# Decode steps of a hybrid decoder layer on half-array tiles, with value blocks spread through DRAM

**Profiler page.** The page is one execution under the profiler, slowest core; times in us unless marked ns, Lnnn a source line. Parts: engine busy times, 40 slices in busy tenths (PEclk is TensorE's granted clock), DMA queues, the critical chain, the costliest instruction groups (busy, mean ns, idle before and its releaser), DMA issues.

```text
span 2130.8 us, 31954 instructions
## 1 busy us (share of the span) xinstructions
PE 1996.9 (94%) x13986; PEld 1859.1 (87%) x13986; DVE 899.7 (42%) x1268; ACT 595.6 (28%) x835; POOL 672.1 (32%) x322
## 2 busy tenths in 40 slices
PE   7999998699899999999999989977999999999996
PEld 7997775599599999999999968757977999999996
DVE  5627776432424320332345567744333433113324
ACT  4114521132333221222321263212323322122221
POOL 2333012333033434333433310134320333343432
PEclk9999899799999999999999999988999999999998
DMA  5422223534322222222253222235252222222221
GB/s 189 133 90 71 92 67 137 189 140 174 124 70 80 80 81 91 87 80 86 84 182 123 80 91 79 94 129 233 80 198 90 70 90 80 80 91 88 80 84 70
DMA packets 65122, 226.55 MB, mean 106 GB/s; under 512 B 11044, under 2 KB 13768, under 8 KB 62808
## 3 DMA queue, kind: packets, MB, share of 16 engines
q1 hardware_dynamic: 64984, 224.52, 30.2%
HBM read 207.19 MB, written 13.76 MB: 104 GB/s over the span
## 4 chain that ended last, share of the span: by engine, by line
PE 89%; DVE 7%; ACT 2%; issue 1%; POOL 1%; DMA 0%; DVEq 0%; ACTq 0%; SPq 0%
PE PS L597 87%; DVE CY L1561 1%; DVE XL L1393 1%; DVE CY L1562 1%; POOL VB L274 1%; PE PS L809 1%; ACT XH L1071 1%; ACT V L1071 0%; PE PS L862 0%; DVE VB L274 0%; DVE RS L1403 0%; DVE S L1988 0%; ACT PX L1071 0%; DVE GT L1576 0%; DVE CY L1556 0%
## 5 line engine op out<-in xcount | busy, mean ns | idle before, releaser
L1035 POOL TENSOR_TENSOR WL<-RAW,WH 128x1024 fp32r<-128x1024 f32 (+1 forms) x244 | 596.8, 2446 | 1111.4 <-ACT WH L1071 1111.4
L597 PE MATMUL PS<-XH,WH 128*128 128x288 f32 x2880 | 623.0, 298 | 31.1 <-DVE XL L1393 15.8
L597 PE MATMUL PS<-XL,WH 128*128 128x288 f32 x2880 | 618.7, 296 | 0.0
L597 PE MATMUL PS<-XH,WL 128*128 128x288 f32 x2880 | 618.4, 297 | 0.0
L1071 ACT ACTIVATE WH<-RAW 128x1024 fp32r<-128x1024 f32 x244 | 258.8, 1060 | 1014.4 <-PE PS L597 1007.2
L597 PEld LDWEIGHTS PS<-XH,WH 128*128 128x128 f32 x2880 | 466.5, 190 | 36.1 <-issue 16.6
L597 PEld LDWEIGHTS PS<-XH,WL 128*128 128x128 f32 x2880 | 466.0, 189 | 0.0
L597 PEld LDWEIGHTS PS<-XL,WH 128*128 128x128 f32 x2880 | 465.9, 189 | 0.0
L597 PE MATMUL PS<-HH,WH 128*128 128x288 f32 x704 | 151.1, 296 | 3.6 <-DVE FT L2056 3.6
L597 PE MATMUL PS<-HL,WH 128*128 128x288 f32 x704 | 150.8, 296 | 0.0
L597 PE MATMUL PS<-HH,WL 128*128 128x288 f32 x704 | 150.7, 296 | 0.0
(11 more groups left out here) (249 smaller groups left out, 2198.2 us busy)
## 6 DMA issues: line engine op xcount, KB each, us to landing
RAW<-in_w_gu SPq DMA_DIRECT2D x88, 512.0 KB, 3.2
RAW<-in_w_dn SPq DMA_DIRECT2D x48, 512.0 KB, 3.2
RAW<-in_w_in SPq DMA_DIRECT2D x44, 512.0 KB, 3.5
KV<-in_cache_k SPq DMA_DIRECT2D x32, 512.0 KB, 7.2
KV<-in_cache_v SPq DMA_DIRECT2D x32, 512.0 KB, 5.0
MW<-in_w_xk SPq DMA_DIRECT2D x16, 512.0 KB, 4.2
RAW<-in_w_v SPq DMA_DIRECT2D x16, 512.0 KB, 3.3
RAW<-in_w_out SPq DMA_DIRECT2D x16, 512.0 KB, 5.5
```

Source lines behind the costliest of these rows:

```text
L597: return nc.tensor.matmul(out, lhsT=lhsT, rhs=rhs, start=start, stop=stop)
L1035: nc.gpsimd.tensor_tensor(WL[:, s, w], RAW[:, r, w], WH[:, s, w].bitcast(f32), ALU.subtract).then_inc(split_done.sem, 1)
```

**Old kernel.**

- time, median of 3 runs: 2133.6 us (2132.2 to 2134.27)
- profiled execution: time / span: 2132.61 us / 2130.8 us
- mean granted TensorE clock: 0.973 of full speed
- TensorE (PE) busy: 1996.9 us (94%)
- VectorE (DVE) busy: 899.7 us (42%)
- ScalarE (ACT) busy: 595.6 us (28%)
- GpSimd (POOL) busy: 672.1 us (32%)
- chain that ended last: PE 89%, DVE 7%, ACT 2%, POOL 1%

**Reference program.**

```python
def layer(x, pos, mem_k, mem_v, state, lw):
    ...
    mix, new_state = mixing(rmsnorm(x, g_mix), pos, state, w_in, w_ga2, b_ga, conv_w, conv_b,
                            b_i, b_f, g_ret, g_gla, g_mlstm, w_out)
    x = x + mix
    x = x + cross_attn(rmsnorm(x, g_xattn), mem_k, mem_v, w_xq, w_xo)
    x = x + swiglu(rmsnorm(x, g_ffn), w_gate, w_up, w_down)
    return x, new_state

def retention(q, k, v, S0):     # 6 heads; GLA (6 heads) and mLSTM (4 heads) have the same shape
    ...
    def step(S, inp):
        qc, kc, vc = inp
        s = jnp.einsum('bhid,bhjd->bhij', qc, kc) * decay
        o = jnp.einsum('bhij,bhjv->bhiv', s, vc) + jnp.einsum('bhid,bhdv->bhiv', qc, S) * q_decay
        S = S * chunk_decay + jnp.einsum('bhjd,bhjv->bhdv', kc * k_decay, vc)
        return S, o
```

**Patch.** The states stay in their plain layout (SC, SCG, SCM) and are used on 64-row halves of the array, with outputs for 32 columns at a time, so that an output tile has 128 partitions (two heads of a pair by 64 tokens) and half the columns. The sample's values are written to a zeroed DRAM tensor (16 small stores a layer) and read back as the spread blocks VB (8 loads of 256 KB a layer). PSUM banks of the sample steps are apart, so that scores and keys no longer wait for the state updates before them. The output product's first two blocks are begun with features 0 to 5 before the last step is gated. In `next_norm` a block of XH is rewritten as soon as the last output block has read it (`x_read`), and half of XL is made before the last block is added. ScalarE evacuates the first half of the values before the gates' sigmoids instead of after them. The load of XT moves behind the first step's outputs.

```diff
+                def own_values_out(b):
+                    r = slice(DEC_S * b, DEC_S * b + DEC_S)
+                    sp.dma_start(diag.ap()[r, 0:12, b, :],
+                                 V[r, NC, 0:768].rearrange("t (h v) -> t h v", h=12)).then_inc(diag_stored.sem, 16)
+                    sp.dma_start(diag.ap()[r, 12:16, b, :],
+                                 V[r, NC, 768:VW].rearrange("t (h v) -> t h v", h=4)[:, :, 0:64]).then_inc(diag_stored.sem, 16)
+
+                def own_values_in(pair, slot):
+                    sp.dma_start(VB[slot][:, :, :, :], diag.ap()[:, 2 * pair:2 * pair + 2, :, :]).then_inc(vb_loaded.sem, 16)
...
+                        own_values_out(n - 6)
 
                 sp.wait_ge(g_ready.sem, g_ready.at(l, 1))
+                sp.dma_start(SC[:, :, :, :], t["sc"][l, :, 0:3]).then_inc(sc_loaded.sem, 16)
                 sp.wait_ge(mb_done.sem, mb_done.at(l, 9))
-                sp.dma_start(SC[:, :, :, :], t["sc"][l, :, 0:3]).then_inc(sc_loaded.sem, 16)
-                sp.dma_start(SBD[:, :, :, :], t["sbd"][l, :, 0:3]).then_inc(sbd_loaded.sem, 16)
-                sp.wait_ge(pre_sub.sem, pre_sub.at(l, 4))
+                sp.wait_ge(diag_stored.sem, diag_stored.at(l, 256))
+                sp.dma_start(SCG[:, :, :, :], t["sc"][l, :, 3:6]).then_inc(scg_loaded.sem, 16)
+                own_values_in(0, 0)
+                sp.wait_ge(ma_done.sem, ma_done.at(l, 12))
+                own_values_in(1, 1)
+                own_values_in(2, 2)
+                sp.wait_ge(mb_done.sem, mb_done.at(l, 12))
                 sp.dma_start(SCM[:, :, :, :], t["scm"][l]).then_inc(scm_loaded.sem, 16)
                 sp.wait_ge(mv_out.sem, mv_out.at(l, 2))
...
-                sp.dma_start(XT[:, :, :], t["x"] if l == 0 else o["y"]).then_inc(xt_loaded.sem, 16)
...
                 sp.wait_ge(mb_done.sem, mb_done.at(l, 13))
-                sp.dma_start(SBD[:, :, :, :], t["sbd"][l, :, 3:6]).then_inc(sbd_loaded.sem, 16)
+                for p in range(3):
+                    own_values_in(3 + p, p)
+                sp.dma_start(XT[:, :, :], t["x"] if l == 0 else o["y"]).then_inc(xt_loaded.sem, 16)
                 sp.wait_ge(st_done.sem, st_done.at(l, 13))
                 sp.dma_start(o["s_st"][l, :, 0:3], SC[:, :, :, :]).then_inc(sc_stored.sem, 16)
-                sp.wait_ge(sc_stored.sem, sc_stored.at(l, 16))
-                sp.dma_start(SC[:, :, :, :], t["sc"][l, :, 3:6]).then_inc(sc_loaded.sem, 16)
                 sp.wait_ge(mb_done.sem, mb_done.at(l, 14))
-                sp.dma_start(SBDM[:, :, :, :], t["sbdm"][l]).then_inc(sbd_loaded.sem, 16)
+                own_values_in(6, 0)
+                own_values_in(7, 1)
+                units("out", "w_out", 3, 5)
                 sp.wait_ge(st_done.sem, st_done.at(l, 14))
-                sp.dma_start(o["s_st"][l, :, 3:6], SC[:, :, :, :]).then_inc(sc_stored.sem, 16)
+                sp.dma_start(o["s_st"][l, :, 3:6], SCG[:, :, :, :]).then_inc(sc_stored.sem, 16)
                 sp.wait_ge(st_done.sem, st_done.at(l, 15))
                 sp.dma_start(o["s_stm"][l], SCM[:, :, :, :]).then_inc(sc_stored.sem, 16)
...
                 sp.wait_ge(gated.sem, gated.at(l, len(STEPS)))
+                units("out", "w_out", 5, 6)
+                sp.wait_ge(sc_stored.sem, sc_stored.at(l, 48))
                 cache(4, 10)
-                units("out", "w_out", 3, 5)
...
                             last = three(outs, wh, wl, hi, lo, k == 0, k == KB - 1)
+                            if stage in ("out", "xo") and b == KB - 1 and k < KB - 1:
+                                last.then_inc(x_read.sem, 1)
                         last.then_inc(unit_done.sem, 1)
...
                     if s >= 2:
-                        if STEPS[s - 2][0] < NC:
-                            pe.wait_ge(oc_ready.sem, oc_ready.at(l, s - 1))
-                        else:
-                            pe.wait_ge(st_done.sem, st_done.at(l, s - 1))
+                        pe.wait_ge(oc_ready.sem, oc_ready.at(l, min(s - 1, 12)))
...
-                    if s >= 2:
+                    if 2 <= s < 3 * NC + 2:
                         pe.wait_ge(st_done.sem, st_done.at(l, s - 1))
+                    kb, at = key_place(s)
...
-                        o2 = bank(ob, 2 * W * p, 2 * W)[0:L]
-                        if c < NC:
-                            mm(o2, QI[:, p0 + p, t0:t0 + L], ST[:, p0 + p, 0:2 * W], True, False)
-                        else:
-                            for b in range(DEC_B):
-                                sbd = SBDM[:, p, b, :] if grp == 2 else SBD[:, p, b, :]
-                                mm(o2, QB[:, p, 64 * b:64 * b + 64], sbd, b == 0, False)
+                        mm(bank(ob, 2 * W * p, 2 * W), QI[:, p0 + p, t0:t0 + L], ST[:, p0 + p, 0:2 * W], True, False)
...
+                def own_outputs(s):
+
+                    grp = STEPS[s][1]
+                    p0, n = GROUPS[grp]
+                    ob, par = output_bank(s), s % 2
+                    W = 65 if grp == 2 else 64
+                    state = (SC, SCG, SCM)[grp]
+                    loaded = (sc_loaded, scg_loaded, scm_loaded)[grp]
+                    pe.wait_ge(gated.sem, gated.at(l, s - 2))
+                    pe.wait_ge(qb_ready.sem, qb_ready.at(l, grp + 1))
+                    pe.wait_ge(loaded.sem, loaded.at(l, 16))
+                    if grp == 2:
+                        pe.wait_ge(oc_ready.sem, oc_ready.at(l, s - 1))
+                    pe.wait_ge(sm_ready.sem, sm_ready.at(l, s + 1))
+                    sm = SMX[0:NS, par, 0:256 * n].rearrange("p (q e i) -> p q e i", q=n, e=2)
+                    for p in range(n):
+                        for j in range(4):
+                            for h in range(2):
+                                for e in range(2):
+                                    r, at = slice(64 * e, 64 * e + 64), 64 * e + 32 * h
+                                    q = QB[r, grp % 2, p, 128 * h + 32 * j:128 * h + 32 * j + 32]
+                                    mm(bank(ob, W * p, W)[at:at + 32], q, state[r, p, 4 * h + j, :], j == 0, False)
                         for e in range(2):
-                            k = KTT[0:64, par, 128 * p + 64 * e:128 * p + 64 * e + 64]
+                            vcol = 128 * (p0 + p) + 64 * e if grp < 2 else 768 + 130 * p + 65 * e
+                            mm(bank(ob, W * p, W)[64 * e:64 * e + 64], sm[:, p, e, 0:NS], V[0:NS, NC, vcol:vcol + W],
+                               False, True)
+                    pe.wait_ge(vb_loaded.sem, vb_loaded.at(l, 16 * (p0 + n)))
+                    if grp >= 1:
+                        pe.wait_ge(st_done.sem, st_done.at(l, 3 * NC + grp))
+                    for p in range(n):
+                        for e in range(2):
+                            k = KTT[0:NS, par, 128 * p + 64 * e:128 * p + 64 * e + 64]
                             last = mm(bank(update_bank(s, p))[64 * e:64 * e + 64], k, VB[p][:, e, :, :], True, True)
                             if grp == 2:
                                 last = mm(bank(update_bank(s, 2), 8 * p, 8)[64 * e:64 * e + 64], k,
-                                          COLS[0:64, COL["batch"]:COL["batch"] + 8], True, True)
+                                          COLS[0:NS, COL["batch"]:COL["batch"] + 8], True, True)
                     last.then_inc(mb_done.sem, 1)
 
...
-                pe.wait_ge(gated.sem, gated.at(l, len(STEPS)))
-                features("out", 0, 8, XH, XL, ol_ready, 0)
+                pe.wait_ge(st_done.sem, st_done.at(l, 3 * NC + 2))
+
+                def out_part(b, start, stop):
+                    s = (U0["out"] + b) % SPLIT_SLOTS
+                    for k in range(start, stop):
+                        if b == 0:
+                            pe.wait_ge(ol_ready.sem, ol_ready.at(l, k + 1))
+                        hi, lo = tokens(XH, XL, k)
+                        last = three([(bank(2 * b, 0, HALF), 0), (bank(2 * b + 1, 0, HALF), 1)],
+                                     WH[:, s, 128 * k:128 * k + 128], WL[:, s, 128 * k:128 * k + 128], hi, lo,
+                                     k == 0, k == KB - 1)
+                    if stop == KB:
+                        last.then_inc(unit_done.sem, 1)
+
+                begin_unit(U0["out"])
+                claim(0, B0["out"])
+                out_part(0, 0, 6)
+                back(len(STEPS) - 1)
+                begin_unit(U0["out"] + 1)
+                claim(1, B0["out"] + 1)
+                pe.wait_ge(oc_ready.sem, oc_ready.at(l, len(STEPS)))
+                out_part(1, 0, 6)
+                out_part(0, 6, KB)
+                out_part(1, 6, KB)
+                features("out", 2, 8, XH, XL)
...
-                    if s >= len(STEPS) - SPLIT_SLOTS:
-                        rests("out", s - len(STEPS) + SPLIT_SLOTS, s - len(STEPS) + SPLIT_SLOTS + 1)
-                    if len(STEPS) - 4 <= s < len(STEPS) - 1:
-
-                        group = s - (len(STEPS) - 4)
```

(163 more changed lines are left out.)

180 lines of the change are left out of this document (100 added, 80 removed).

**Predicted.** TensorE (94% busy) was taken to bound the kernel. Gains of 40 us in the sample steps, about 13 from the norm and 4 from the value order sum to 57, less 3 for new waits: 2080 us, range 2060 to 2105.

**Effect.** The kernel now needs 3.1% less time.

The changed kernel takes 2068.21 us (median of 4 runs, 2066.09 to 2070.02) beside 2133.83 us before: a ratio of 0.969, 95% interval 0.9678 to 0.9702. It is 65.6 us faster; the spans of the two profiled executions, 2130.8 and 2067.4 us, differ by 63.4 us.

What follows compares the result with a forecast made beforehand.

Steps and rivals of the forecast that it cites:

- a serial chain through VectorE and GpSimd: In the sample steps, the rest of layer 1's 54.4 us beside about 29.7 us of matmuls; includes 5.81 us of GpSimd's spread values.
- the stretch: Sample steps from the first group's products to the output product: 54.4 us to become 31 to 34, 40 us gained in all.
- the norm: Block-wise norm in the gap after `out` and `xo`: of 15.8 us of waits for XL, about 13 should go.
- the order of the values: Value order, acting on 9.0 us of TensorE's waits for V: 4 us counted as gain.
- the early output product: Output product begun while the last group is still normalised; 3 us of stall at its beginning counted in the new stretch.
- the first group: First piece of the new sample-step stretch, forecast at 10 us.
- the rest: End of the new sample-step stretch: 4 us for the last updates and 3 of stall at the output product's beginning.
- The middle piece: In the new stretch, 14 to 17 us for DMA transfers with their latency, the second group's matmuls hidden under them.
- The reason given for the spread values: In the sample steps, the change takes spreading off the engines; GpSimd's spread values were 5.81 us of layer 1's chain.
- The matmuls were said to remain: Sample-step matmuls, about 29.7 us in three groups in layer 1, stay, more and smaller ones; no separate gain given.
- The way to a slower kernel: Value blocks queued behind XT get a quarter of the DMA rate, about 52 us instead of 12.3; near 2158 us; slower 0.05.

**Why the prediction was right, and where its terms were off.**

The prediction was 2080 us with a range of 2060 to 2105, and 2068.21 us was measured. The direction and the range held; the gain was 65.6 us where about 54 were forecast. The mechanism, a serial chain through VectorE and GpSimd that goes, was right for the largest part. That the sum came within 12 us is in part luck: the stretch and the norm brought more than forecast, one gain was not counted, and the order of the values and the early output product brought less.

The main cause is that the sample steps became shorter: from 66.0 us in each layer to 37.3 and 39.0, 55.7 of the 63.4 us between the spans. The output product behind them took no less (64.2 us before, 65.8 and 65.3 after). Taken together the two stretches went from 130.2 us a layer to 103.1 and 104.3: 53.0 us. The largest piece is the chain: with all of it through VectorE and GpSimd put back (spread values, waits for state updates, queries placed late, the output product begun after the last gate) the two stretches took 117.5 and 117.3 us, so it is 27.4 us (25.3 by the medians of the kernels). With only the order of the half-array matmuls changed, so that neighbours lay on one tile, they took 110.4 and 110.1 us: 13.1 us for the tiles side by side, measured at a lower granted clock (0.58 in the sample steps beside 0.74 and 0.63). With the norm after the product as before they took 107.6 and 108.3 us: 8.5 us. That makes 49.0 of the 53.0 us. The division is rough, since each part was undone with the others in place: with the chain back, the sample steps still took 10 us a layer less than before (56.1 and 55.9 beside 66.0), which no single run divides between the half-array tiles and the separate PSUM banks. The norm behind `xo` gave 3.9 us more in each layer.

- The stretch from the first group's products to the output product was to go from 54.4 us to 31 to 34. It went to 30.6 us in layer 0 (356.2 to 386.8) and 32.2 in layer 1 (1370.66 to 1402.9). This step was right in size. Its pieces, as forecast, in layer 0 and in layer 1: the first group 10, 5.2 and 9.14 us; from its end to the last values' landing 14 to 17, 20.6 and 18.4; the rest 7, 4.8 and 4.7. The first group's two figures are the same work at the full clock and at about the lower one. The middle piece was forecast as one run of transfers with the second group's matmuls hidden under it. In layer 1 it was a load of 5.97 us, 4.1 us of the second group's state updates, which had waited for that load, and a second load of 6.14 us, which was issued only after them. The size came out near by a path that was only half the one forecast.
- The sum left out what lies ahead of that stretch. From the first sample scores to the first products it was 11.5 us before (1395.2 to 1406.74), in which VectorE cleared the queries (1.51 us) and made spread values (1.21 us); it is 6.8 us after (1363.9 to 1370.66). That gave 4.8 us a layer that no term counted: the changed kernel clears the queries before the first scores and loads the values.
- The reason given for the spread values, that they leave the engines, holds only for the first group. With them made by the engines again, and all else as changed, the kernel took 2077.06 us, 8.9 more; 3.8 us a layer of it lie ahead of the first group's products. The later groups with the way to the output product took 24.0 us beside 25.4 and 23.1 with the loads. There a wait for GpSimd (6.1 us in all) had turned into a wait for DMA (12.7 us).
- The matmuls were said to remain, more and smaller ones, and the sum gave them next to no gain. That term was mis-sized: the query products of one pair of heads took 1.96 us before and 0.65 after, both at the full clock, and in layer 1 the 96 query matmul records of the first group start within 3.3 us when neighbours use different tiles and within 7.1 us when they share one. The kernel with them in line took 2084.31 us, 16.1 more. The Trainium skill, in TensorEngine Tiling (Array Packing), Key Properties, says that different tiles can load weights and multiply in parallel; the two traces agree, with 3.3 against 7.1 us.
- About 13 us were forecast for the block-wise norm, less than the 15.8 us that TensorE's waits for XL add up to. The waits were the right measure: `xo` with its norm went from 63.1 to 59.2 us in both layers. With the old norm put back the kernel took 2088.54 us, 20.3 more by the medians and 16.4 by the spans; the four stretches with the norms show 17.6.
- The output product was to begin while the last group is normalised, with 3 us of stall, and this brought little. In layer 0 it starts 7.6 us sooner than with the product begun whole, and the stretch takes 5.6 us longer, since the third block's weights wait for the first block's buffer (3.0 us of waits for weights in all) and the last group's own matmuls and more work at the lower clock lie in it (0.94 granted in that window against 0.97). Begun whole, the kernel took 2071.65 us, only 3.4 more. This and the norm's gain cancel in the stretch behind the sample steps, which is why it looks unchanged at 65 us.
- The order of the values was to give 4 us. Waits for V fell by 5.2 us, but the stretch from the value product to the gates' product went from 65.9 to 66.7 us in layer 0 and from 65.9 to 64.4 in layer 1: 0.7 us in all. In layer 0 TensorE waited 4.5 us in that stretch where it had waited 6.2, but its granted clock was 0.92 beside 0.97. No run undid this part alone.
- The way to a slower kernel, the loads of values getting a quarter of the DMA rate behind XT, did not come about: the window over them in layer 1 moved 274 GB/s, and the loads landed after 3.6 to 7.7 us. Its sum was also a little off: four times 12.3 us is 49, not 52.

**What to carry to other kernels.**

Where several engines pass a short job around, undo the parts of a change together as well as singly: here three parts cost 14.1 us one by one, and the chain of these and a fourth 25.3 by the median, since what one part exposes another partly hides. Issue small matmuls so that neighbours lie on different tiles: at the lower clock a pair's products took 1.08 us in that order and 2.36 with neighbours on one tile. Beginning a product early is worth what the clock and the weight buffers leave of it; here interleaved blocks that held every weight buffer gave most of it back.

**What the runs showed of the hardware that was not expected.**

In the run with the whole chain put back, matmuls that the edit does not touch ran at two rates. A window of the second gate and up products in layer 0 holds 464 matmuls in 60 us, all of it busy and at full granted clock:

```profile
840.00:900.00 60.00, 60.00 (x464) 60.00 (x463) 21.23 (x20) 16.31 (x20) 24.99 (x10) 1.00 0.23 80
```

The changed kernel has 453 there:

```profile
840.00:900.00 60.00, 60.00 (x453) 60.00 (x452) 18.98 (x18) 15.72 (x19) 22.40 (x9) 1.00 0.26 88
```

That is 129.3 ns a matmul against 132.5 (60 us over the count), with the same tiles and shapes. The higher rate is not that kernel's alone: from 100 to 150 us the changed kernel ran 387 matmuls where the run with the chain put back ran 378 and the kernel before 378, again all busy at full granted clock. So it comes in single stages of some executions. Two of the runs with the chain put back took 2086.45 and 2086.99 us (the latter is the profiled one), the two others 2099.99 and 2100.88. Whether the rate makes that difference, and what sets it, stays open, since only one execution has a trace.

The clock within the sample steps did not rise when they became shorter: 0.77 granted before, 0.74 and 0.63 after, with TensorE busy 26.92 of 37.3 and 32.12 of 39.0 us. In one execution the same first group took 5.20 us at a granted clock of 1.00 in layer 0 and 9.14 us at 0.51 in layer 1, so a comparison of single stretches has to look at the clock first.
